# Channel tiles outside, all of x inside, for the first two weight tiles of a hybrid decoder layer

### What is the reference?

```python
proj = u @ w_in                                   # u: x_prompt (1, 1024, 1024) and x_sample (8, 8, 1024), float32
q, k, v, g_gla, z_lr, x_rg, g_rg = jnp.split(proj, IN_SPLITS, axis=-1)
# low-rank stage: decays of the gated linear attention
log_a = jax.nn.log_sigmoid((z_lr @ gla_w_gate + gla_b_gate).astype(jnp.float32)) / GATE_TAU
o, s_new = gla_chunked(q, k, v, log_a, s_gla)
# recurrent chain: causal conv, block-diagonal gates, scan
xc, buf_new = causal_conv(x_rg, conv_buf, rg_conv_w, rg_conv_b)
r = sigmoid(einsum(xc, w_a) + b_a); i = sigmoid(einsum(xc, w_x) + b_x)
a = exp(-RG_C * softplus(-lam) * r); u = sqrt(-expm1(2 * log_a)) * (i * xc)
h_t = a_t * h_{t-1} + u_t
y = concat([y_gla, hs * gelu(g_rg)]) @ w_out       # then layer norm, SwiGLU, layer norm
```

### Which lines change?

Units 0 to 5 are renumbered: tile 0 with chunks 0 to 2, then tile 1 with chunks 0 to 2, each in a bank of its own (banks 0 to 5). For channel tiles 0 to 5 all six units take their products of one channel tile before the next. Channel tiles 6 and 7 follow for tile 0 first, then for tile 1. The parts of x lie in one tensor, and its loads go channel tile by channel tile. The low-rank products wait until after the first gates, in banks 6, 7 and 4, 5. Gates, reads, convs and decays get a new order on TensorE, ScalarE and VectorE, and the swaps stand elsewhere in the queue of transfers.

```diff
-UNITS = [(t, k) for k in range(NCH) for t in (0, 1)] + [(t, k) for t in range(2, N_WT) for k in range(NCH)]
+UNITS = [(t, k) for t in range(N_WT) for k in range(NCH)]
+FIRST = 2 * NCH
+SPLIT = KC - 2
+Z_ORDER = [2, 1, 0]
...
+X_LOADS = [(0, k, k + 1) for k in range(NCH)] + [(c, 0, NCH) for c in range(1, KC)]
+X_PARTS = [(c, k, k + 1) for c in range(4) for k in range(NCH)] + [(c, 0, NCH) for c in range(4, KC)]
...
@@ block.sync
+            swap(0)
             tile(3)
             tile(4)
-            swap(0)
             swap(1)
             tile(5)
+            swap(2)
             tile(6)
-            swap(2)
             tile(7)
             swap(3)
@@ block.tensor
-                out, (high, low) = ps[u % 4][:, 0:CN], weights(t, c)
+                out, (high, low) = ps[u if u < FIRST else u % 4][:, 0:CN], weights(t, c)
...
+            def lowrank(i):
+
+                k, bank = Z_ORDER[i], 4 if i == 1 else 6
+                if i == 0:
                     pe.wait_ge(wgate_loaded, 16)
+                    pe.wait_ge(z_read, NCH)
+                    pe.wait_ge(gates_read, 2)
+                elif i == 1:
+                    pe.wait_ge(gates_read, 3)
+                else:
+                    pe.wait_ge(lowrank_read, 2)
...
             def gates(c, j):
                 if n == 0:
                     pe.wait_ge(gw_loaded, 16)
+                    pe.wait_ge(proj_read, FIRST)
+                if n == 1:
+                    pe.wait_ge(z_read, NCH)
+                if n == NCH:
                     pe.wait_ge(lowrank_read, 2 * NCH)
-                    pe.wait_ge(z_read, NCH)
...
-            for c in range(KC):
-                first_units(0, c)
-...
-            lowrank(2)
-            for c in range(KC):
-                first_units(2, c, (1,))
+            for c in range(SPLIT):
+                for k in range(NCH):
+                    for t in range(2):
+                        first_products(t, k, c)
                 if c == 3:
                     pe.wait_ge(zw_loaded, 16)
+                    z_products(0, range(4))
+                    z_products(1, range(4))
+            for k in range(NCH):
+                for c in range(SPLIT, KC):
+                    first_products(0, k, c)
+            z_products(0, range(4, KC))
+            z_products(1, range(4, KC))
+            for k in range(NCH):
+                for c in range(SPLIT, KC):
+                    first_products(1, k, c)
+            z_products(2, range(KC))
             unit(6)
-            unit(7)
             gates(0, 0)
             gates(0, 1)
-            unit(8, lambda: gates(0, 2))
-            gates(1, 0)
-            unit(9, lambda: gates(1, 1))
+            unit(7, lambda: gates(0, 2))
+            lowrank(0)
+            unit(8, lambda: lowrank(1))
+            lowrank(2)
+            unit(9, lambda: gates(1, 0))
+            gates(1, 1)
             unit(10, lambda: gates(1, 2))
-            for u in range(11, 15):
-                unit(u)
+            unit(11)
+            unit(12)
             gates(2, 0)
-            unit(15, lambda: gates(2, 1))
+            unit(13, lambda: gates(2, 1))
+            unit(14, lambda: gates(2, 2))
+            unit(15)
             unit(16)
-            unit(17)
-            gates(2, 2)
+            gates(3, 0)
+            unit(17, lambda: gates(3, 1))
             turn_kd(0)
             turn_kd(1)
...
-                if t >= NT - 3:
-                    gates(3, t - (NT - 3))
+                if t == 0:
+                    gates(3, 2)
@@ block.scalar
             rg_tanh(0, 0)
             rg_tanh(0, 1)
             rg_tanh(0, 2)
+            read(7)
             rg_decays(0)
+            read_lowrank(0)
+            tile_highs(3)
+            read_lowrank(1)
+            tile_highs(4)
             read(8)
+            rg_root(0)
+            read_lowrank(2)
             rg_tanh(1, 0)
             rg_tanh(1, 1)
+            read(9)
+            act.wait_ge(lowrank_read, 2 * NCH)
+            step(act.activation(soft[:, :, :], cum[:, :, :], ACT.Abs))
+            rg_tanh(1, 2)
+            rg_decays(1)
...
@@ block.vector
             rg_conv(0)
             rg_conv(1)
             tile_lows(3)
-            log_decays()
             tile_lows(4)
-            cum_decays()
             rg_decay(0)
             rg_conv(2)
             rg_scan(0)
             tile_lows(5)
+            rg_decay(1)
+            log_decays()
+            cum_decays()
+            rg_conv(3)
             tile_lows(6)
-            rg_decay(1)
-            rg_conv(3)
+            rg_scan(1)
+            tile_lows(7)
             decayed_keys(0)
-            tile_lows(7)
...
```

More of the change, by code:

```diff
@@ L104, with load_of, part_of @@
 SHIFT_BANK = 1
-X_CUTS = [8, 4, 4]
 N_WARM = 11
-UNITS = [(t, k) for k in range(NCH) for t in (0, 1)] + [(t, k) for t in range(2, N_WT) for k in range(NCH)]
+UNITS = [(t, k) for t in range(N_WT) for k in range(NCH)]
+FIRST = 2 * NCH
+SPLIT = KC - 2
+Z_ORDER = [2, 1, 0]
 M_BANKS = [(len(UNITS) + i) % 4 for i in range(4)]
 W01_PARTS = [(0, 1), (1, 2), (2, 4), (4, KC)]
+X_LOADS = [(0, k, k + 1) for k in range(NCH)] + [(c, 0, NCH) for c in range(1, KC)]
+X_PARTS = [(c, k, k + 1) for c in range(4) for k in range(NCH)] + [(c, 0, NCH) for c in range(4, KC)]
+def load_of(c, k):
+    return [i for i, (d, k0, k1) in enumerate(X_LOADS) if d == c and k0 <= k < k1][0]
+def part_of(c, k):
+    return [i for i, (d, k0, k1) in enumerate(X_PARTS) if d == c and k0 <= k < k1][0]
 KD_CUTS = [0, 2 * CN, PRE]
@@ L176, in build @@
         CHUNK_AT = [R_X + 2 * (NCH - 1 - k) * KC * CN * 4 for k in range(NCH)]
-        xl = [at(f"xl{k}", [P, KC, CN], CHUNK_AT[k], F32R) for k in range(NCH)]
-        xh = [at(f"xh{k}", [P, KC, CN], CHUNK_AT[k] + KC * CN * 4, F32R) for k in range(NCH)]
+        x_hl = at("x_hl", [P, NCH, 2, KC, CN], R_X, F32R)
+        xl, xh = ([x_hl[:, NCH - 1 - k, half, :, :] for k in range(NCH)] for half in (0, 1))
         slot = [at(f"slot{s}", [P, BLK, P], R_X + s * BLK * P * 4) for s in range(SLOTS)]
@@ L199, in build @@
         R_RG = region(8 * size([P, XW]))
-        x_raw = [at(f"x_raw{k}", [P, KC, CN], R_RG + k * KC * CN * 4) for k in range(NCH)]
+        x_all = at("x_all", [P, NCH, KC, CN], R_RG)
+        x_raw = [x_all[:, NCH - 1 - k, :, :] for k in range(NCH)]
         assert NCH * KC * CN * 4 <= 8 * size([P, XW])
@@ L269, in build @@
         wgate_loaded, xo_loaded, state_loaded = sem("wgate_loaded"), sem("xo_loaded"), sem("state_loaded")
-        x_loaded = [sem(f"x_loaded{i}") for i in range(sum(X_CUTS))]
+        x_loaded = [sem(f"x_loaded{i}") for i in range(len(X_LOADS))]
         tile_loaded = [sem(f"tile_loaded{b}") for b in range(len(tile_at))]
@@ L310, in tile_slot @@
             return RING_TILES.index(n) % RING if n in RING_TILES else RING + COLUMN_TILES.index(n)
-        X_PARTS = [(k, slice(c, c + KC // X_CUTS[k])) for k in range(NCH) for c in range(0, KC, KC // X_CUTS[k])]
-        X_FIRST = [(k, c.start) for k, c in X_PARTS]
         block = ctx.enter_context(nc.Block())
@@ L321, in x_part @@
             def x_part(i):
-                k, c = X_PARTS[i]
-                sp.dma_start(x_raw[k][:, c, :], xt[k][:, c, :]).then_inc(x_loaded[i], 16)
+                c, k0, k1 = X_LOADS[i]
+                r = slice(NCH - k1, NCH - k0)
+                sp.dma_start(x_all[:, r, c, :], xt[:, c, r, :]).then_inc(x_loaded[i], 16)
             def tile(n):
@@ L370, in _ @@
             x_part(0)
+            x_part(1)
+            x_part(2)
             w01_part(1)
-            x_part(1)
+            x_part(3)
             w01_part(2)
-            x_part(2)
-            x_part(3)
+            x_part(4)
             sp.dma_start(zw[:, :, :], zw_in).then_inc(zw_loaded, 16)
+            x_part(5)
             w01_part(3)
-            for i in range(4, 10):
-                x_part(i)
+            x_part(6)
+            x_part(7)
             sp.dma_start(par[:, :], par_in).then_inc(par_loaded, 16)
+            x_part(8)
+            x_part(9)
             sp.dma_start(wgate[:, :, :], wgate_in).then_inc(wgate_loaded, 16)
-            for i in range(10, sum(X_CUTS)):
-                x_part(i)
             tile(2)
@@ L488, in unit, with z_products @@
                 ins.then_inc(proj_done, 1)
-            def z_products(k, tiles):
-                if k == 2 and tiles[0] == 0:
+            def z_products(i, tiles):
+                k = Z_ORDER[i]
+                if i == 2 and tiles[0] == 0:
                     pe.wait_ge(z_read, 1)
@@ L496, in z_products @@
                     r = slice(ZR * (c % 4), ZR * (c % 4) + ZR)
-                    if (k, c) in X_FIRST:
-                        pe.wait_ge(x_loaded[X_FIRST.index((k, c))], 16)
-                    ins = pe.matmul(ps[6 + k % 2][r, 0:CN], zw[:, c, :], x_raw[k][:, c, :], start=(c < 4), stop=(c >= 4))
+                    if i == 0:
+                        pe.wait_ge(x_loaded[load_of(c, k)], 16)
+                    elif c == 0:
```

(197 more changed lines are left out.)

### What did one profiled run look like?

How to read it: one execution, slowest core, us unless ns; L and a number is a source line. 1 busy time by engine, 2 the same in 40 slices (tenths; PEclk the granted TensorE clock), 3 DMA queues, 4 the chain that set the end, 5 groups by cost and what they waited for, 6 DMA issues and landing times.

```text
span 318.0 us, 5512 instructions; the slowest of 8 cores (310.5 to 318.0 us)
## 1 busy us (share of the span) xinstructions
PE 298.2 (94%) x2368; PEld 280.3 (88%) x2368; DVE 137.1 (43%) x264; ACT 121.0 (38%) x210; POOL 14.5 (5%) x37
## 2 busy tenths in 40 slices
PE   7699996999999898999999999999999999999990
PEld 6588794789988896899899989999999999999990
DVE  2524699484993899175633672000100000001115
ACT  4535693779274956642385242000000102000103
POOL 1020000000000000000001230000000000000202
PEclk9989998799999999999999999999999999999996
DMA  6994037012218953899567867898998889960002
GB/s 164 271 305 150 2 77 190 3 66 52 83 66 271 308 215 123 281 306 345 158 223 239 274 209 259 271 304 278 299 284 274 270 295 289 300 191 2 0 2 70
DMA packets 13336, 61.75 MB, mean 194 GB/s; under 512 B 1792, under 2 KB 4224, under 8 KB 7680
## 3 DMA queue, kind: packets, MB, share of 16 engines
q1 hardware_dynamic: 13312, 61.40, 60.5%
HBM read 58.44 MB, written 0.84 MB: 186 GB/s over the span
## 4 chain that ended last, share of the span: by engine, by line
PE 77%; DVE 8%; DMA 7%; ACT 4%; SPq 2%; issue 1%; ACTq 0%; DVEq 0%
PE ps L790 25%; PE ps L833 13%; PE ps L666 8%; PE ps L475 5%; PE ps L476 5%; PE ps L477 5%; PE ps L782 3%; DMA xs<-xc 3%; DMA raw<-w_in 2%; PE ps L545 2%; DMA raw<-xn 2%; PE ps L580 1%; DVE xc L1154 1%; PE ps L581 1%; PE ps L582 1%; PE ps L525 1%
## 5 line engine op out<-in xcount | busy, mean ns | idle before, releaser
L790 PE MATMUL ps<-x,slot 128*128 128x136 f32 x672 | 78.1, 279 | 0.4 <-ACT x L1075 0.4
L790 PEld LDWEIGHTS ps<-x,slot 128*128 128x128 f32 x672 | 77.9, 190 | 0.6 <-ACT x L1075 0.6
L475 PE MATMUL ps<-xh,hi 128*128 128x344 f32 x144 | 49.6, 344 | 4.4 <-DVE xl L1098 4.4
L476 PE MATMUL ps<-xl,hi 128*128 128x344 f32 x144 | 47.2, 328 | 0.0
L477 PE MATMUL ps<-xh,lo 128*128 128x344 f32 x144 | 47.1, 327 | 0.0
L833 PE MATMUL ps<-hid,slot 128*128 128x136 f32 x352 | 41.3, 279 | 0.0
L833 PEld LDWEIGHTS ps<-hid,slot 128*128 128x128 f32 x352 | 41.0, 190 | 0.0
L475 PEld LDWEIGHTS ps<-xh,hi 128*128 128x128 f32 x144 | 28.1, 195 | 11.6 <-DVE xl L1098 5.9
L1412 DVE TENSOR_TENSOR hid<-sl,ps 128x136 f32<-128x136 f32 x21 | 6.2, 296 | 68.6 <-PE ps L790 68.2
L1087 ACT ACTIVATE sl<-ps 128x136 f32<-128x136 f32 x21 | 6.0, 284 | 67.4 <-PE ps L790 67.4
L476 PEld LDWEIGHTS ps<-xl,hi 128*128 128x128 f32 x144 | 28.2, 196 | 0.3
(11 more groups left out here) (220 smaller groups left out, 370.6 us busy)
## 6 DMA issues: line engine op xcount, KB each, us to landing
slot<-stream SPq DMA_DIRECT2D x44, 1024.0 KB, 5.6
raw<-xn SPq DMA_DIRECT2D x7, 512.0 KB, 6.0
x_raw<-xt SPq DMA_DIRECT2D x8, 344.0 KB, 8.4
xs<-xc SPq DMA_DIRECT2D x8, 259.0 KB, 5.1
raw<-wt SPq DMA_DIRECT2D x4, 512.0 KB, 6.5
x_raw<-xt SPq DMA_DIRECT2D x8, 172.0 KB, 6.5
x_own<-xo SPq DMA_DIRECT2D x1, 544.0 KB, 12.0
y_out<-res SPq DMA_DIRECT2D x4, 136.0 KB, 1.8
```

What stands on the lines that cost most here:

```text
L475: pe.matmul(out, high, xh[k][:, c, :], start=(c == 0), stop=False)
L476: pe.matmul(out, high, xl[k][:, c, :], start=False, stop=False)
L790: return pe.matmul(ps[2 * m + f % 2][:, 0:W], weight(B_GU + (2 * f + m) * KC + c), x1[:, c, :], start=(c == 0), stop=(c == KC - 1))
```

### What were the times without the change?

| what | value |
|---|---|
| time, median of 3 runs | 321.13 us (320.54 to 321.29) |
| the profiled execution | 319.77 us, span of its slowest core 318.0 us |
| TensorE matmul (PE) busy | 298.2 us, 94% of the span |
| VectorE (DVE) busy | 137.1 us, 43% |
| ScalarE (ACT) busy | 121.0 us, 38% |
| granted TensorE clock, mean of the eight cores | 0.975 to 0.990 |
| 344-column products of a unit at full clock, from one to the next (chain of waits, 42.62 us) | 0.16 us |
| xs<-xc (the swap), issue to landing | 5.1 us median |
| x_raw<-xt, 344 KB and 172 KB parts, issue to landing | 8.4 us and 6.5 us median |

### Did it help?

Run time went up by 1.4%.

| | before | after |
|---|---|---|
| time, median of 4 runs | 320.84 us | 325.59 us |
| ratio, 95% interval | 1 | 1.0145 (1.0111 to 1.0178) |
| the profiled execution, span of its slowest core | 318.0 us (core 1) | 323.7 us (core 2) |
| mean over the cores: first gates start | 51.9 us | 43.2 us |
| mean over the cores: product behind the state products starts | 125.5 us | 132.2 us |

The change made the kernel slower by 1.45%, 4.65 us of 320.84. All ratios, and the times given for the experiments, use undisturbed executions only; of the four after, one took 348.99 us, and the other three have a median of 325.10 us. The last three rows are read from the timeline of TensorE on every core. gates(c, j) are the gate products of channel tile c in column range j; both are counted from 0.

The account below looks back on a forecast made before the run. TensorE was taken to set the pace up to about 130 us, with nothing changed behind. Removed stops and clock losses (12.5 us) against 14.3 us added gave +1.8 us: 322.9 us, range 317.5 to 326.5 us.

Parts of the forecast that it names:

- The two stops that it named: New TensorE waits forecast before gates(1, 0), 5.4 us, and before gates(3, 0), about 3.7 us.
- gates(1, 0) now needs the last low-rank read ... a stop of 5.4 us.: Before gates(1, 0): 16.5 us of chain through ScalarE and VectorE against 11.1 us of TensorE work, so TensorE waits 5.4 us.
- gates(3, 0) moves ahead of unit 17 ... a stop of about 3.7 us.: Before gates(3, 0): conv follows VectorE's decays, its swap lands 5.1 us later, so TensorE waits about 3.7 us.
- the third conv chain being ready: At gates(3, 0): the strongest way to a faster kernel, stop and clock loss gone, near 317.5 us; faster had chance 0.34.
- 3.7 us for the clock after both.: Behind the waits before gates(1, 0) and gates(3, 0): a lower TensorE clock was to add 3.7 us.
- about what the transfers bring, so I leave 1.5 us of the 4.4.: First stage: 18 products (2.8 us) per 644 KB channel tile match the transfers, so 1.5 us of waits for x remain.
- The first gates wait for nothing.: Before the first gates: conv starts about 10 us earlier while TensorE has 24 products left, so the 3.0 us swap wait goes.
- the front term: First stage: TensorE's waits for the low parts of x were to fall from 4.4 us to 1.5 us.

### Why the prediction had the right sign and less than half the size

The kernel got 4.65 us slower (ratio 1.0145, interval 1.0111 to 1.0178). The prediction was 1.8 us slower, with a chance of 0.48 on slower; the measured median of 325.6 us lies in its range of 317.5 to 326.5 us, near the upper end. The two stops that it named are there, but that the time still fell into the range owes something to luck: its largest error, 5.1 us in the first stage, was partly offset by 3.1 us of errors the other way.

**The main cause.** gates(1, 0), the first gate products of the second channel tile, wait for the last read of the low-rank products, and ScalarE made this read behind rg_root(0), a square root that has nothing to do with it and that waits for a decay on VectorE. TensorE stood still for 4.5 us on every core. With the read put ahead of the root, and nothing else changed, the kernel took 319.92 us beside 320.13 us of the kernel before, ratio 0.9999. It is level and not faster, as a second stop, before gates(3, 0), is still there and uses up what the change had won elsewhere. The kernel that keeps the new first stage and goes back to the old order behind it had a ratio of 0.9967. Both say the same: it is the order behind the first gates that costs, not the first stage.

**"gates(1, 0) now needs the last low-rank read ... a stop of 5.4 us."** Right in mechanism: the stop was 4.5 us, and its releaser was the low-rank read behind root, decay and the high part of tile 4, link by link as counted from the diff. Counting the work on both sides from a common event, gates(0, 2), was what found it.

**"gates(3, 0) moves ahead of unit 17 ... a stop of about 3.7 us."** These are the first gates of the fourth channel tile. Right in mechanism: 2.3 us after the change, 3.4 us once the first stop was away. What holds it is VectorE's run of decay, log decays, sums and conv. In the kernel with the read ahead of the root, the two cumulative sums were cut to 8 of 1032 columns, 4.5 us less on VectorE; the stop was gone and the ratio fell from 0.9999 to 0.9831. The conv is not the only way through which this run acts: in the changed kernel with only the conv moved ahead of the sums, the wait for the swap went, one of 1.8 us for a tanh on ScalarE came at the next gate, and the kernel stayed at 1.0131. The prediction did not see this second link: the tanh started 0.09 us after the scan on VectorE that frees its buffers (105.44 and 105.35 us). It gave the third conv chain being ready as the way to a faster kernel, at 317.5 us; with the conv ahead of the sums that did not happen.

**"3.7 us for the clock after both."** The products behind the two stops ran at 0.29 us instead of 0.16 us. The granted clock was at half from the end of the first stop at 64.3 to 68.8 us and from 102.9 to 106.4 us, together 8.0 us, so 4.0 us were lost. That term was about right.

**The step that failed: "about what the transfers bring, so I leave 1.5 us of the 4.4."** With all of x inside, each channel tile feeds 18 products, and the prediction expected TensorE's waits for x to fall from 4.4 to 1.5 us, and the low clock behind them to go. The waits for x were 6.6 us on the slowest core after the change, and 4.2 us in the mean over the cores where they had been 3.7 us. The step held 644 KB for 2.8 us of products, 230 GB/s, against rows of 10 to 20 us (295 GB/s). In the first 10 us the transfers brought 184 GB/s before and 146 GB/s after on the slowest cores, 175 and 156 in the mean over the cores. The wait goes back to them: ScalarE, which makes the high part of x before VectorE can make the low part, stood still for the loads of x for 2.9 us before and for 10.3 us after, again in the mean. The kernel with the new first stage alone started its first gates 2.3 us earlier than the kernel before (49.6 and 51.9 us, mean over the cores), and 1.7 us of that is the swap. So the stage itself won 0.6 us where 2.9 us of waits and 1.7 us of clock were booked. Loads in pieces twice as long did not help (1.0008). Whether a faster transfer alone would end these waits, or the order in which the parts are asked for and split has its share, was not tried and stays open.

**"The first gates wait for nothing."** On the slowest core they waited 0.6 us for a read on ScalarE. On six of the eight they waited 0.4 to 1.5 us for the swap, so of 1.7 us of this wait before, in the mean over the cores, 0.7 us were left.

**The sum again, from the two traces' slowest cores.** Gone: the swap 3.0, a stop for ScalarE 1.4 that the prediction left out, and at half pace 3.4 us (15.4 to 18.8 us) and 5.8 us (53.9 to 59.7 us), so 4.6 us; together 9.0 us. New: waits for x 6.6 - 4.4 = 2.2, the two stops 4.5 + 2.3, one of 0.6 for a read, 4.0 for the clock; together 13.6 us. The difference is 4.6 us, beside 5.7 us between the spans. The rest lies behind 140 us, where the prediction put nothing: the slowest core after spent 164.4 to 167.8 us at half pace, 1.7 us lost, and the slowest core before had no such stretch there. Against the forecast of 1.8 us the 4.6 us are 2.8 us more: 5.1 us from the front term (2.2 us more waits instead of 2.9 us less), 0.8 us from the clock, less 1.7 us for stops that were shorter than forecast and 1.4 us for the stop left out. These are two cores of two executions. In the mean over all eight the waits for x grew by 0.5 us and not by 2.2, the swap gave 1.0 us and not 3.0, and the spans grew by 7.4 us.

### What carries over to other kernels?

When work moves to another place in several in-order queues, take each wait that moves, name the event from which both sides run, and add up the work on each side; here that showed both stops before the kernel ran. Look above all at what stands ahead of the releasing instruction in its own queue: a read that a busy engine waits for must not stand behind an instruction that waits for a third engine. Expect part of what a removed stop gives to come back at the next gate of the same chain: of 4.5 us, 1.1 us came back at the next stop and 0.8 us at two small ones; and take a transfer rate from the stretch in which it is needed, as the first 10 us brought about 0.6 of the rate of the next 10 (175 and 303 GB/s before, 156 and 282 after, mean of eight cores).

### What did the runs show that was not expected?

With the low-rank read ahead of the root and the fourth conv ahead of the sums, a buffer and not data held the gates: the tanh of the fourth channel tile started 0.09 us after the scan of the second (98.02 and 97.93 us), as the two share buffers. So moving the conv ahead of 7 us of other work gave nothing (ratio 1.0016, and 0.9999 without this move).

Doubling the length of the pieces in which most of x is moved brought no higher rate from 10 to 20 us: 282 GB/s in the mean of eight cores, where the six kernels with the shorter pieces had 282 to 295, although a third of all pieces under 2 KB went (6176 to 3920).
